# Hybrid decoder layer with a 64-expert MoE on one core: experts chosen by matched maxima, slot table by one-hot matmuls, routing weights as extra columns of the gathered rows

## The chip, the core and the metric

One core of a Trainium2 chip runs the whole layer for one sequence of 1024 tokens of width 1024. The metric is the device time of one execution in microseconds. Five engines run their own instruction streams and wait on semaphores: PE (matmuls), DVE (elementwise work), ACT (activations and copies), POOL (indirect DMAs and one subtraction for each block), SP (issues DMAs).

## The reference

The layer is a mixer (RG-LRU and differential attention, merged by gates) and then a mixture of experts. The change touches only the second part:

```python
scores = jax.nn.sigmoid((xf @ w_router).astype(jnp.float32))       # T x 64
choice = scores + e_bias
grp_score = lax.top_k(choice.reshape(T, 8, 8), 2)[0].sum(-1)        # best two of each group of 8
_, top_g = lax.top_k(grp_score, 4)                                  # 4 groups stay
choice = jnp.where(jnp.repeat(gmask, 8, axis=1), choice, -jnp.inf)
_, top_e = lax.top_k(choice, 8)                                     # 8 experts of each token
wts = take_along_axis(scores, top_e); wts = wts / (wts.sum(-1) + 1e-20) * 2.5
...
# tokens sorted by expert, each expert padded to blocks of 128 slots; for each block:
xb = x_pad[tok]
hb = jax.nn.silu(xb @ w1_e[e]) * (xb @ w3_e[e])
yb = (hb @ w2_e[e]) * wt[:, None]
acc.at[tok].add(yb)
...
shared = (jax.nn.silu(xf @ w1_s) * (xf @ w3_s)) @ w2_s              # the shared expert, all tokens
```

## The kernel before

The instruction order of each engine is written out by hand. Tokens stand in 8 tiles of 128 (`t`, `TT = 8`). After the mixer the normalized rows `h2t` go to DRAM (`h2d`, 1152 rows of 1024 floats) and, turned, to `hT`. Then come three stages.

**Routing.** PE computes the router's logits, ACT their sigmoid `sco`. DVE finds the chosen experts: `max` over each group of 8 (64 instructions), `max` and `max_index` over group scores and over experts, and then one-hot tables `oh` of 128 x 8 x 64 for each tile, whose sum over the 8 choices is the 0/1 matrix `M` (L1808, L1811). PE turns `M` into ranks inside each expert by multiplying it with a triangle and with ones, in plain fp32 (L1047), and into counts (L1050). DVE makes the weights, the block count of each expert, the block ends `pend` and each choice's slot number `slots` (L1833 to L1845), and then the block table `tbf` / `tbi` (expert, buffer parity, load counts of each block, up to L1864). POOL scatters (token, weight) of each choice to the table in DRAM with 64 indirect DMAs (L712). SP reads the table back (L586), writes the block table to DRAM and reads it back as one row `tbrow` (L588, L590). PE turns the slot table (L1063), and ACT copies it to `tokT` (tokens of each block, one column a block) and `wtT` (weights).

**Shared expert.** PE does, for each tile, up (`shared_up`, L1025, 8 fp32 matmuls of 512 columns), a turn of the hidden block (L1020) and down (L1032). It runs `shared_up` of tiles 0 and 1 before the ranks. The `down` of tile t waits for the copy of tile t-1's result by ACT and DVE (`yd`, L1871), which on DVE stands behind the whole routing arithmetic for tile 0. SP stores the results to `acc` (L583).

**Routed experts.** The kernel runs 101 blocks for these inputs. In a loop of two blocks `g` a turn: POOL gathers 128 rows of `h2d` for block g+3 (`gather`: copy of the index column, L717, and indirect DMA, L718), PE turns them, ACT rounds them (`xTh`), DVE subtracts to get the remainder (`xTl`, `rows_rest`), and likewise for the weights (`W13h` by ACT, `W13l` by DVE in four parts, `W2h` by ACT, `W2l` half by DVE, half by POOL, L734). PE multiplies in three passes (L767 to L769). ACT takes the sigmoid, DVE multiplies twice (`hidden_block`, L1904 and L1906), ACT copies the result out and scales it by `wtT` (L1425), POOL adds it to `acc` by an indirect DMA (L727). The expert weights are double buffered: 3 MB an expert, loaded by SP. DVE's order for one block is `hidden_rest`, `down_rest`, two parts of `up_rest`, `hidden_block`, `rows_rest`, the other two parts. `value_load` reads a number from `tbrow` into a register of the engine's queue; `hold` waits for a semaphore and counts one up itself.

Of the kernel before, what the change touches and what calls it, by code (L numbers as in the profile page):

```python
# [13 lines left out]
P = 128  # L14
# [5 lines left out]
HD = 64  # L20
# [16 lines left out]
def layer(nc, a, out):  # L37
# [6 lines left out]
    with ctx:  # L44
# [72 lines left out]
        xTh = at("xTh", TMP + 24, [P, KT, P], f32r)  # L117
        xTl = at("xTl", TMP + 28, [P, KT, P], f32r)
        sgr = at("sgr", TMP + 40, [P, FE])
        hbr = at("hbr", TMP + 41, [P, FE])  # L120
        hTh = at("hTh", TMP + 42, [P, FT, P], f32r)
        hTl = at("hTl", TMP + 43, [P, FT, P], f32r)
# [4 lines left out]
        xg = at("xg", TMP + 16, [P, 2, D])  # L127
        yo = at("yo", TMP + 32, [P, 2, D])
        wr = at("wr", TMP + 40, [P, KT, NE])
        M = at("M", TMP + 42, [P, TT, NE])  # L130

        oh = at("oh", 48, [P, TT * TOP, NE])
        oh2 = at("oh2", 32, [P, TT * TOP, NE])
        sco = at("sco", TMP + 16, [P, TT, NE])
        cho = at("cho", TMP + 18, [P, TT, NE])
        pos = at("pos", TMP + 20, [P, TT, NE])
        g8 = at("g8", TMP + 22, [P, TT * NG, 8])
        gm4 = at("gm4", TMP + 24, [P, TT, TOPG, NG])
# [3 lines left out]
        tab = at("tab", TMP + 44, [P, P, 2])  # L142
# [7 lines left out]
        wtT = at("wtT", CON + 1, [P, P])  # L150
# [72 lines left out]
        tbi = small("tbi", 4, i32)  # L223
# [4 lines left out]
        tbrow = small("tbrow", 4 * P, i32, parts=1)  # L228

# [113 lines left out]
        s_blocks_stored = sem("s_blocks_stored")  # L343
# [176 lines left out]
        def _(sp):  # L520
# [56 lines left out]
            sp.wait_ge(s_slot, 1)  # L577
            for b in range(2):
                expert_up(b, b)
            for t in range(TT):  # L580
# [4 lines left out]
            sp.wait_ge(s_sct, 16 * TT * TOP)  # L585
            sp.dma_start(tab[:, :, :], tabd.rearrange("(g s) c -> g s c", s=P)).then_inc(s_table_loaded, 16)  # L586
            sp.wait_ge(s_blocks_ready, 2)
            sp.dma_start(tbd, tbi[:, :]).then_inc(s_blocks_stored, 16)  # L588
            sp.wait_ge(s_blocks_stored, 16)
            sp.dma_start(tbrow[:, :], tbd.rearrange("(o g) c -> o (g c)", o=1)).then_inc(s_blocks_loaded, 16)  # L590
# [35 lines left out]
        def _(pool):  # L626
# [58 lines left out]
            lp(pool.iota(io64[:, :], [[1, NE]], base=0, channel_multiplier=0, allow_small_or_imprecise_dtypes=True),  # L685
               wait=False)
            lp(pool.iota(ioP[:, :], [[0, 1]], base=0, channel_multiplier=1, allow_small_or_imprecise_dtypes=True),
               wait=False)
            lp(pool.iota(thr[:, :], [[P, 8]], base=P, channel_multiplier=0, allow_small_or_imprecise_dtypes=True),
               wait=False)  # L690
            pv = pairs[:, :].rearrange("p (t k c) -> p t k c", t=TT, k=TOP)
            for t in range(TT):
                lp(pool.iota(pv[:, t, :, 0], [[0, TOP]], base=t * P, channel_multiplier=1,
                             allow_small_or_imprecise_dtypes=True), wait=False)

            lp(pool.iota(tab[:, :, 0], [[1, P]], base=T, channel_multiplier=0, allow_small_or_imprecise_dtypes=True),
               wait=False)

            lp(pool.iota(tokT[:, P:P + 2], [[0, 2]], base=T, channel_multiplier=1), wait=False)
            lp(pool.memset(tab[:, :, 1], 0.0))  # L700
            pool.dma_start(tabd.rearrange("(g s) c -> g s c", s=P), tab[:, :, :]).then_inc(s_tb0, 16)
# [35 lines left out]
            pool.wait_ge(s_table_copied, 2)  # L737
            pool.wait_ge(s_blocks_ready, 2)
            pool.wait_ge(s_blocks_loaded, 16)
# [6 lines left out]
            pool.wait_ge(s_rows_turned, 1)  # L746
            gather(2, 0)
            pool.wait_ge(s_rows_turned, 2)
            gather(3, 1)
# [31 lines left out]
        def _(pe):  # L781
# [262 lines left out]
            pe.wait_ge(s_M, TT)  # L1044
            for t in range(TT):
                for j in range(t + 1):
                    pe.matmul(PS[:, 0, t * NE:(t + 1) * NE], (tri if j == t else ones)[:, :], M[:, j, :],  # L1047
                              start=(j == 0), stop=(j == t))
            for j in range(TT):
                last = pe.matmul(PS[:, 1, 0:NE], ones[:, :], M[:, j, :], start=(j == 0), stop=(j == TT - 1))  # L1050
            last.then_inc(s_rk, 1)
            for t in range(TT):
# [7 lines left out]
            pe.wait_ge(s_table_loaded, 16)  # L1060
            pe.wait_ge(s_blocks_ready, 1)
            for c in range(2):
                pe.transpose(PS[:, c, 0:P], tab[:, :, c], ident[:, :]).then_inc(s_table_turned, 1)  # L1063
            pe.wait_ge(s_table_copied, 2)
            pe.wait_ge(s_blocks_loaded, 16)
# [51 lines left out]
        def _(act):  # L1117
# [250 lines left out]
            act.wait_ge(s_table_turned, 2)  # L1368
            act.activation(tokT[:, 0:P], PS[:, 0, 0:P], ACT.Copy).then_inc(s_table_copied, 1)
            act.activation(wtT[:, :], PS[:, 1, 0:P], ACT.Copy).then_inc(s_table_copied, 1)  # L1370
            act.wait_ge(s_table_copied, 2)
# [6 lines left out]
            act.wait_ge(s_blocks_loaded, 16)  # L1378
# [89 lines left out]
        def _(dve):  # L1468
# [292 lines left out]
            dve.wait_ge(s_pool_step, 5 + 13 + 1)  # L1761
# [8 lines left out]
            tiles = range(TT)  # L1770

            def each(op, ns=tiles):

                for n in ns:
                    lr(op(n), wait=False)
                lr.wait()

            def eight(buf, t):
                return buf[:, 8 * t:8 * t + 8]


            dve.wait_ge(s_sco, 1)
            each(lambda t: dve.tensor_tensor(cho[:, t, :], sco[:, t, :], ebias[:, :], ALU.add))
            each(lambda n: dve.max(g8[:, n, :], cho[:, n // NG, n % NG * 8:n % NG * 8 + 8]), range(TT * NG))
            lr(dve.tensor_tensor(gs[:, :], g8[:, :, 0], g8[:, :, 1], ALU.add))
            each(lambda t: dve.max(eight(gv, t), eight(gs, t)))
            each(lambda t: dve.max_index(eight(gi, t), eight(gv, t), eight(gs, t)))
            lr(dve.tensor_copy(gif[:, :], gi[:, :]))
            each(lambda t: dve.tensor_tensor(gm4[:, t, :, :], over(io64[:, 0:NG], TOPG, True),
                                             over(gif[:, 8 * t:8 * t + TOPG], NG, False), ALU.is_equal))  # L1790
# [171 lines left out]
```

## Time and profile before

| | |
|---|---|
| median of 3 runs | 2618.25 us (2611.18 to 2619.2) |
| the profiled execution | 2607.63 us, its span 2606.0 us |
| busy shares of the span | PE 89%, DVE 64%, ACT 54%, POOL 32% |
| routed blocks | 101, one `sgr` instruction of L1904 each, from 1471.4 to 2549.6 us |
| routing and shared expert | from 1302.45 us (first DVE instruction on the scores) to 1463.62 us (first routed matmul) |

Read the shares as averages over stages with different limits: up to 1302 us the change touches nothing, between 1302 and 1464 us the chain goes through DVE, POOL and DMA, and from there to 2554 us through the routed loop.

### The profile page before, as it was taken

The page shows a single profiled execution, that of the slowest core. Times are in us where ns is not written, and L with a number is a line of the kernel's source. Part 1 is how long each engine was busy: PE and PEld are TensorE (multiplying, and loading weights), DVE is VectorE, ACT ScalarE, POOL GpSimd, SP SyncE. Part 2 cuts the span into 40 slices and gives each one's busy share as a digit, 9 for nine tenths or more (in the row PEclk, how much of TensorE's full clock was granted, in tenths as well). Part 3 has the DMA queues.
Part 4 walks back from the last instruction along what each step waited for, and adds up shares of the span by engine and source line. Part 5 has one row for each costly group of instructions (what it writes and reads, how often), then busy time and mean ns, then how long its engine had stood idle before and what let it go on. Part 6 is the DMA issues. An engine that isn't in the chain of part 4 may idle for free.

```text
span 2606.0 us, 41235 instructions
## 1 busy us (share of the span) xinstructions
PE 2311.8 (89%) x10796; PEld 1794.8 (69%) x10796; DVE 1658.7 (64%) x2228; ACT 1409.4 (54%) x2076; POOL 824.6 (32%) x661
## 2 busy tenths in 40 slices
PE   4999999999999989989779488899999998988992
PEld 3777888987777768844644376777777777776771
DVE  6567212025455441542381488899999989988995
ACT  5168211136666551003301377788888878877883
POOL 1000000000000001000107365666676666666662
PEclk7999999999999999999679799999999999999996
DMA  6111123101011016650303389969799799899985
GB/s 245 55 47 43 50 73 112 34 25 41 33 41 57 33 54 263 224 190 10 114 8 115 100 274 359 348 157 289 211 280 332 210 295 310 269 298 327 286 263 176
DMA packets 292142, 433.31 MB, mean 166 GB/s; under 512 B 12931, under 2 KB 232348, under 8 KB 291773
## 3 DMA queue, kind: packets, MB, share of 16 engines
q1 hardware_dynamic: 247628, 268.90, 29.7%
q0 software_dynamic: 44224, 163.27, 22.6%
q8 instruction: 50, 0.82, 0.1%
q14 instruction: 32, 0.25, 0.0%
q10 hardware_dynamic: 208, 0.07, 0.0%
HBM read 353.35 MB, written 79.37 MB: 166 GB/s over the span
## 4 chain that ended last, share of the span: by engine, by line
PE 56%; DVE 11%; issue 10%; DMA 9%; ACTq 5%; ACT 4%; POOL 3%; DVEq 2%; SPq 0%; POOLq 0%
PE PS L767 14%; PE PS L769 13%; PE PS L768 13%; DMA W<-in_w_e_dram 7%; PE PS L974 4%; DVE W13l L1732 4%; PE PS L878 3%; PE PS L928 2%; POOL slot_table_dram L712 2%; ACTq L517 2%; ACTq L513 2%; ACT W13h L1396 2%; PE PS L906 1%; PE PS L829 1%; PE PS L1014 1%
## 5 line engine op out<-in xcount | busy, mean ns | idle before, releaser
L1732 DVE TENSOR_TENSOR W13l<-W,W13h 128x1024 fp32r<-128x1024 f32 x408 | 560.3, 1411 | 64.7 <-ACT W13h L1396 64.4
L1396 ACT ACTIVATE W13h<-W 128x1024 fp32r x408 | 418.5, 1051 | 48.2 <-DMA W<-in_w_e_dram 37.1
L767 PE MATMUL PS<-W13h,xTh 128*128 128x512 f32 x808 | 326.4, 404 | 85.2 <-DVE xTl L1732 84.9
L734 POOL TENSOR_TENSOR W2l<-W,W2h 128x1024 fp32r<-128x1024 f32 x101 | 281.3, 2785 | 135.9 <-ACT W2h L1405 133.3
L767 PE MATMUL PS<-hH,Wh 128*128 128x512 f32 x768 | 317.2, 413 | 6.4 <-DVE hL L1533 6.1
L769 PE MATMUL PS<-W13h,xTl 128*128 128x512 f32 x808 | 318.3, 394 | 0.0
L768 PE MATMUL PS<-W13l,xTh 128*128 128x512 f32 x808 | 317.7, 393 | 0.0
L769 PE MATMUL PS<-hH,Wl 128*128 128x512 f32 x768 | 301.2, 392 | 0.0
L768 PE MATMUL PS<-hL,Wh 128*128 128x512 f32 x768 | 300.6, 391 | 0.0
L767 PEld LDWEIGHTS PS<-W13h,xTh 128*128 128x128 f32 x808 | 153.4, 190 | 134.6 <-issue 105.6
L1732 DVE TENSOR_TENSOR W2l<-W,W2h 128x1024 fp32r<-128x1024 f32 x101 | 237.7, 2354 | 0.5 <-issue 0.2
L1507 DVE TENSOR_TENSOR Wl<-Wraw,Wh 128x1024 fp32r<-128x1024 f32 x64 | 78.2, 1223 | 241.7 <-ACT Wh L1143 241.3
L727 POOL DMA_INDIRECT moe_sum_dram<-yo,sidx x101 | 178.0, 1762 | 116.5 <-POOL sidx L724 60.9
L1405 ACT ACTIVATE W2h<-W 128x1024 fp32r x202 | 203.0, 1053 | 9.4
L767 PEld LDWEIGHTS PS<-hH,Wh 128*128 128x128 f32 x768 | 144.6, 188 | 65.9 <-issue 31.0
L767 PE MATMUL PS<-W2h,hTh 128*128 128x512 f32 x404 | 169.2, 419 | 21.4 <-ACT yo L1425 12.9
L769 PEld LDWEIGHTS PS<-W13h,xTl 128*128 128x128 f32 x808 | 153.3, 190 | 33.6
L768 PEld LDWEIGHTS PS<-W13l,xTh 128*128 128x128 f32 x808 | 153.7, 190 | 29.2
L658 POOL DMA_DIRECT2D heads_hi_dram<-oTh x8 | 4.3, 533 | 515.6 <-ACT oTh L1284 515.6
L769 PEld LDWEIGHTS PS<-hH,Wl 128*128 128x128 f32 x768 | 144.7, 188 | 31.6
L768 PEld LDWEIGHTS PS<-hL,Wh 128*128 128x128 f32 x768 | 145.1, 189 | 27.2 <-issue 1.9
L769 PE MATMUL PS<-W2h,hTl 128*128 128x512 f32 x404 | 160.9, 398 | 0.0
(302 smaller groups left out, 4523.7 us busy)
## 6 DMA issues: line engine op xcount, KB each, us to landing
W<-in_w_e_dram SPq DMA_DIRECT2D x192, 1024.0 KB, 10.3
Wraw<-in_w_in_dram SPq DMA_DIRECT2D x56, 512.0 KB, 3.7
AW<-in_w_ada_dram POOLq DMA_DIRECT2D x12, 2048.0 KB, 13.5
XS<-in_x_dram SPq DMA_DIRECT2D x4, 1024.0 KB, 8.2
Wraw<-in_w_proj_rnn_dram SPq DMA_DIRECT2D x8, 512.0 KB, 3.7
gated_dram<-gateT POOLq DMA_DIRECT2D x8, 512.0 KB, 3.6
heads_hi_dram<-oTh POOLq DMA_DIRECT2D x8, 512.0 KB, 2.9
heads_lo_dram<-oTl POOLq DMA_DIRECT2D x8, 512.0 KB, 3.5
```

The source lines that it names most:

```text
L513: return eng.value_load(tbrow[0:1, ds(4 * g, 1)], min_val=0, max_val=1)
L727: pool.indirect_dma_start(acc, bass.IndirectOffsetOnAxis(sidx[:, b:b + 1], 0), yo[:, b, :], None, compute_op=ALU.add).then_inc(ro["st"], 16)
L734: pool.tensor_tensor(W2l[1][:, :], W2[:, ds(par, 1), 1, :].rearrange("p o n -> p (o n)"), W2h[:, 1, :].bitcast(fp32), ALU.subtract).then_i ...
L767: pe.matmul(dst, lh, rh, start=first, stop=False)
L768: pe.matmul(dst, lh, rl, start=False, stop=False)
L769: return pe.matmul(dst, ll, rh, start=False, stop=last)
L878: last = pe.matmul(pair(c)[:, n0:n1], QK[h % 2][c * HD:(c + 1) * HD, 0, qt * P:(qt + 1) * P], QK[h % 2][c * HD:(c + 1) * HD, 1, n0:n1], st ...
L974: last = pe.matmul(PS[:, 2 * p + half, :], MG[:, k, t * P:(t + 1) * P], W[:, :, k, :], start=(k == 0), stop=(k == KT - 1))
L1396: act.activation(W13h[:, b, 2 * c:2 * c + 2, :], W13[:, ds(par, 1), 2 * c:2 * c + 2, :].rearrange("p o k n -> p (o k) n"), ACT.Copy)\
L1405: act.activation(W2h[:, f, :], W2[:, ds(par, 1), f, :].rearrange("p o n -> p (o n)"), ACT.Copy)\
L1507: dve.tensor_tensor(Wl[:, r % 2, :, :], Wraw[:, t % 4, :, :], Wh[:, r % 2, :, :].bitcast(fp32), ALU.subtract).then_inc(s_lo, 1)
L1732: dve.tensor_tensor(out_, whole, exact.bitcast(fp32), ALU.subtract).then_inc(s, 1)
```

## The change

The routing arithmetic is rewritten so that no index is ever made. The two best of each group of 8 come from pairwise maxima and minima over all tiles at once (11 instructions in the place of 64 `max` and an add). `match_replace` overwrites the 8 largest values of a row with a very low one, and a comparison then gives `M`; in f32r, since PE now multiplies it so. The ranks take 8 matmuls in the place of 36. The weight matrix `wd` (128 x 8 x 64, zero where not chosen) is stored behind the rows of `h2d`, which are now 1088 floats wide.

The slot table is no longer scattered. Slots are split into a block number and a place in the block; for each choice DVE makes two one-hot rows, `ohg` (the block) and `ohs` (the place, times the token number less 1024), and PE sums their products over all 64 choices into one 128 x 128 table (`table`, between the shared tiles 1 to 4). ACT adds 1024 and writes `tokT`. The block table is turned by 4 small matmuls and copied to `tbrow`. The weight of a row is taken in the loop: `rows_rest` reads the block's expert into a register and copies the one column `xg[:, b, D + e]` to `wcol`, and `hidden_block` multiplies by it; the scaling on ACT is dropped, and POOL's next gather into the buffer waits for that copy. The first expert loads no longer wait for the slots.

```diff
-            each(lambda n: dve.max(g8[:, n, :], cho[:, n // NG, n % NG * 8:n % NG * 8 + 8]), range(TT * NG))
...
+            lr(dve.tensor_tensor(hi4, c3[:, :, 0:4], c3[:, :, 4:8], ALU.max), wait=False)
...
-            each(lambda t: dve.tensor_tensor(hot(t), over(io64[:, :], TOP, True), over(eight(idxf, t), NE, False),
-                                             ALU.is_equal))
-            for t in tiles:
-                dve.tensor_reduce(M[:, t, :], hot(t).rearrange("p k e -> p e k"), AX.X, ALU.add).then_inc(s_M, 1)
+            tiles(lambda t: dve.match_replace(chr_[:, t, :], eight(v8, t), cho[:, t, :], -3e38))
+            dve.tensor_scalar(flat(M), flat(chr_), -1e38, None, ALU.is_lt).then_inc(s_M, 1)
...
+            def hot(t):
+                if t >= 2:
+                    dve.wait_ge(s_hot_used, t - 1)
+                for k in range(TOP):
+                    n = TOP * t + k
+                    lr(dve.tensor_scalar(ohg[:, t % 2, k, :], io128[:, :], slgf[:, n:n + 1], None, ALU.is_equal),
+                       wait=False)
+                    ins = dve.tensor_scalar(ohs[:, t % 2, k, :], io129[:, :], sll[:, n:n + 1], slv[:, n:n + 1],
+                                            ALU.is_equal, ALU.mult)
...
+            for t in range(2):
+                hot(t)
...
+                if 1 <= t <= 3:
+                    hot(2 * t)
+                    hot(2 * t + 1)
...
-            for t in range(TT):
-                for k in range(TOP):
-                    pool.indirect_dma_start(tabd, bass.IndirectOffsetOnAxis(slots[:, t * TOP + k:t * TOP + k + 1], 0),
-                                            pv[:, t, k, :], None).then_inc(s_sct, 16)
...
+            def table(t):
+                pe.wait_ge(s_hot, t + 1)
+                for k in range(TOP):
+                    last = pe.matmul(PS[:, 7, 0:P], ohs[:, t % 2, k, :], ohg[:, t % 2, k, :],
+                                     start=(t == 0 and k == 0), stop=(t == TT - 1 and k == TOP - 1))
...
-            def rows_rest(g):
+            def rows_rest(g, b):
+                e = dve.value_load(tbrow[0:1, ds(4 * g + 3, 1)], min_val=0, max_val=NE - 1)
                 for half in range(2):
                     hold(dve, s_xh, 2 * g + half + 1)
                     rest(xTl[:, 4 * half:4 * half + 4, :].rearrange("p k n -> p (k n)"), PS[:, half, :],
...
+                    hold(dve, ro["hb"], g - 1)
+                    dve.tensor_copy(wcol[:, b:b + 1], xg[:, b, ds(D + e, 1)]).then_inc(s_wcol, 1)
...
                 hold(dve, ro["t"], g + 1)
-                dve.tensor_tensor(hbr[:, :], sgr[:, :], PS[:, 2 + b, FE:2 * FE], ALU.mult).then_inc(ro["hb"], 1)
+                hold(dve, s_wcol, g + 1)
+                stt(out=hbr[:, :], in0=sgr[:, :], scalar=wcol[:, b:b + 1], in1=PS[:, 2 + b, FE:2 * FE],
+                    op0=ALU.mult, op1=ALU.mult).then_inc(ro["hb"], 1)
...
                     hold(pool, s_rows_turned, g + 2)
+                    hold(pool, s_wcol, g + 2)
                     gather(g + 3, j)
...
-                act.activation(yo[:, b, :], pair(2), ACT.Copy, scale=wtT[:, ds(g, 1)]).then_inc(ro["ya"], 1)
+                act.activation(yo[:, b, :], pair(2), ACT.Copy).then_inc(ro["ya"], 1)
```

**DVE in the routed loop, before.** From the two multiplications of one block to the register loads at the start of the next. ISA rows and REGISTER_ALU rows are work of the engine's queue; TENSOR_LOAD is a `value_load`.

```order
L1904 TENSOR_TENSOR sgr<-sgr,PS 128x256
L1906 TENSOR_TENSOR hbr<-sgr,PS 128x256
L503 ISA
L1732 TENSOR_TENSOR xTl<-PS,xTh 128x512
L503 REGISTER_ALU
L1732 TENSOR_TENSOR xTl<-PS,xTh 128x512
```

**The same place after.**

```order
L1949 TENSOR_TENSOR sgr<-sgr,PS 128x256
L1952 SCALAR_TENSOR_TENSOR hbr<-sgr,wcol,PS 128x256
L1935 ISA
L1935 TENSOR_LOAD tbrow
L1935 ISA x2
L506 ISA
L1751 TENSOR_TENSOR xTl<-PS,xTh 128x512
L506 REGISTER_ALU
L1751 TENSOR_TENSOR xTl<-PS,xTh 128x512
L1944 ISA
L1944 COPY wcol<-xg 128x1
```

Between `hbr` and the first `xTl` now stands a register load with its register work, and behind the second `xTl` a copy of one element a partition.

**PE from the router's end to the third shared tile, before** (`shared_up` of two tiles, ranks, counts, then turn, down, turn, up).

```order
L1025 MATMUL PS<-WT,hT 128x512 x16
...
L1047 MATMUL PS<-M,tri 128x64
L1047 MATMUL PS<-M,ones 128x64 x7
L1047 MATMUL PS<-M,tri 128x64
L1050 MATMUL PS<-M,ones 128x64 x8
L1020 MATMUL PS<-ident,hb 128x128 x2
L1032 MATMUL PS<-W2s,hbT 128x512 x4
L1020 MATMUL PS<-ident,hb 128x128 x2
L1025 MATMUL PS<-WT,hT 128x512 x8
L1032 MATMUL PS<-W2s,hbT 128x512 x4
```

**The same place after.**

```order
L1022 MATMUL PS<-WT,hT 128x512 x16
L1044 MATMUL PS<-M,tri_r 128x512
L1047 MATMUL PS<-M,ones_r 128x448
...
L1047 MATMUL PS<-M,ones_r 128x64
L1050 MATMUL PS<-M,ones_r 128x64 x8
L1017 MATMUL PS<-ident,hb 128x128 x2
L1029 MATMUL PS<-W2s,hbT 128x512 x4
L1017 MATMUL PS<-ident,hb 128x128 x2
L1022 MATMUL PS<-WT,hT 128x512 x8
L1029 MATMUL PS<-W2s,hbT 128x512 x4
L1058 MATMUL PS<-ohg,ohs 128x128 x16
```

The ranks are fewer and wider, and 16 one-hot matmuls follow the `down` of each of the tiles 1 to 4.

## Rows read from the trace of the kernel before

**Rows 1.** Busy time by stretch: shared expert, and routed loop from first to last `sgr`

```profile
core 0: us, PE busy (x) PEld busy (x) DVE busy (x) ACT busy (x) POOL busy (x), PEclk, DMA share, GB/s
1349.00:1434.00 85.00, 75.73 (x181) 33.80 (x180) 26.29 (x68) 9.15 (x22) 52.03 (x54) 0.93 0.28 94
1471.43:2549.64 1078.21, 969.78 (x4597) 784.19 (x4595) 997.89 (x1003) 864.32 (x1105) 707.58 (x498) 0.99 0.90 277
```

**Rows 2.** Timeline of DVE in the routing stage (start, us, operation)

```profile
1302.45 1.17 DVE L1783 TENSOR_TENSOR cho<-sco,ebias 128x64 f32<-128x64 f32 x8 [31.48 <-ACT sco L1357]
...
1323.33 7.44 DVE L1811 TENSOR_REDUCE M<-oh 128x64 f32<-128x512 f32 x8 [0.15 <-DVE oh L1808]
...
1349.90 0.23 DVE L1833 COPY nbk<-PS 128x64 f32<-128x64 f32 x1 [4.66 <-PE PS L1050]
...
1364.87 0.25 DVE L1847 TENSOR_SCALAR posab<-pend,ioP 128x64 f32<-128x64 f32 x1
...
1369.73 0.68 DVE L1871 COPY yo<-PS 128x512 f32<-128x512 f32 x1
```

**Rows 3.** Timeline of PE in the routing and shared stage

```profile
1301.47 16.33 PE L1025 MATMUL PS<-WT,hT 128*128 128x512 f32 x32
...
1346.25 3.62 PE L1050 MATMUL PS<-M,ones 128*128 128x64 f32 x16
...
1370.51 5.66 PE L1032 MATMUL PS<-W2s,hbT 128*128 128x512 f32 x8 [7.28 <-issue]
...
1431.73 1.88 PE L1032 MATMUL PS<-W2s,hbT 128*128 128x512 f32 x4
...
1463.62 0.76 PE L767 MATMUL PS<-W13h,xTh 128*128 128x512 f32 x1 [2.45 <-DVE xTl L1732]
```

**Rows 4.** The 64 scatters, by group (busy, mean ns, idle before)

```profile
L712 POOL DMA_INDIRECT slot_table_dram<-pairs,slots x64 | 62.1, 970 | 108.4 <-DVE slots L1845 89.2 <-issue 19.2
```

**Rows 5.** Timeline of ACT, its first routed instruction

```profile
1454.75 3.90 ACT L1396 ACTIVATE W13h<-W 128x1024 fp32r x4 [3.31 <-issue]
```

**Rows 6.** DMA issues of the shared results (count, size, us to landing)

```profile
moe_sum_dram<-yo SPq DMA_DIRECT2D x8, 512.0 KB, 2.9
```

**Rows 7.** Timeline of DVE, one block of the routed loop

```profile
2003.96 0.41 DVE L1904 TENSOR_TENSOR sgr<-sgr,PS 128x256 f32<-128x256 f32 x1
2004.52 0.42 DVE L1906 TENSOR_TENSOR hbr<-sgr,PS 128x256 f32<-128x256 f32 x1
2004.86 1.28 DVE L1732 TENSOR_TENSOR xTl<-PS,xTh 128x512 fp32r<-128x512 f32 x2
2006.06 2.35 DVE L1732 TENSOR_TENSOR W13l<-W,W13h 128x1024 fp32r<-128x1024 f32 x2
...
2008.65 1.22 DVE L1732 TENSOR_TENSOR W2l<-W,W2h 128x1024 fp32r<-128x1024 f32 x1
2009.79 4.57 DVE L1732 TENSOR_TENSOR W13l<-W,W13h 128x1024 fp32r<-128x1024 f32 x2
2014.28 0.41 DVE L1904 TENSOR_TENSOR sgr<-sgr,PS 128x256 f32<-128x256 f32 x1
```

**Rows 8.** Timeline of POOL, the same block

```profile
2008.64 3.50 POOL L734 TENSOR_TENSOR W2l<-W,W2h 128x1024 fp32r<-128x1024 f32 x1 [0.49 <-ACT W2h L1405]
2012.09 1.18 POOL L724 COPY sidx<-tokT 128x1 int32 x1
...
2016.92 1.55 POOL L718 DMA_INDIRECT xg<-h_dram,idxb  x1 [0.83 <-POOL idxb L717]
```

**Rows 9.** All register loads from `tbrow` on DVE's queue (ns min/median/max)

```profile
L513 DVEq TENSOR_LOAD <-tbrow x203: 302/315/1491, 1452.8 to 2552.2; - x102
```

**Rows 10.** One register load in the chain: first piece, load, last piece

```profile
2005.63 0.06 DVEq L513
...
2005.72 0.32 DVEq L513
...
2006.30 0.02 DVEq L513
```

**Rows 11.** All `sgr` instructions of the loop, and who waited for weights, 1600 to 2560 us

```profile
L1904 DVE TENSOR_TENSOR sgr<-sgr,PS x101: 405/408/423, 1471.4 to 2549.6; 128x256 f32<-128x256 f32 x101
...
ACT W13h L1396 <- DMA W<-in_w_e_dram: 25.0, 14, 5.8
```

**Rows 12.** Nearest rows for the new one-hot work: DVE 128x128 tensor_scalar, PE 128-column matmuls

```profile
1157.61 3.22 DVE L1724 TENSOR_SCALAR dg<-ident,rows_c 128x128 f32<-128x128 f32 x16 [0.16 <-DVE rows_c L1717]
...
2012.09 1.03 PE L1072 MATMUL PS<-ident,xg 128*128 128x128 f32 x8
```

More of the change, by code:

```diff
@@ L116, in layer @@
         W2l = [at("W2l0", TMP + 8, [P, D], f32r), at("W2l1", TMP + 44, [P, D], f32r)]
[L117 to L122, printed above, removed]
+        xTh = at("xTh", TMP + 24.5, [P, KT, P], f32r)
+        xTl = at("xTl", TMP + 28.5, [P, KT, P], f32r)
+        sgr = at("sgr", TMP + 40.5, [P, FE])
+        hbr = at("hbr", TMP + 41.5, [P, FE])
+        hTh = at("hTh", TMP + 42.5, [P, FT, P], f32r)
         W2s = at("W2s", 112, [P, FT, D])
@@ L1043, in _ @@
                 shared_up(t)
[L1044 to L1048, printed above, removed]
+            pe.wait_ge(s_M, 1)
+            one = ones_r[:, :]
+            m8 = M[:, :, :].rearrange("p t e -> p (t e)")
+            pe.matmul(PS[:, 0, :], tri_r[:, :], m8, start=True, stop=False)
+            for j in range(TT - 1):
+                n = TT - 1 - j
+                pe.matmul(PS[:, 0, (j + 1) * NE:], one, M[:, j, :].rearrange("p (o e) -> p o e", o=1)
+                          .broadcast_to([P, n, NE]), start=False, stop=(j == TT - 2))
             for j in range(TT):
-                last = pe.matmul(PS[:, 1, 0:NE], ones[:, :], M[:, j, :], start=(j == 0), stop=(j == TT - 1))
+                last = pe.matmul(PS[:, 1, 0:NE], one, M[:, j, :], start=(j == 0), stop=(j == TT - 1))
             last.then_inc(s_rk, 1)
+            def table(t):
+                pe.wait_ge(s_hot, t + 1)
+                if t == 0:
+                    pe.wait_ge(s_sco, 1)
+                for k in range(TOP):
+                    last = pe.matmul(PS[:, 7, 0:P], ohs[:, t % 2, k, :], ohg[:, t % 2, k, :],
+                                     start=(t == 0 and k == 0), stop=(t == TT - 1 and k == TOP - 1))
+                last.then_inc(s_hot_used, 1)
             for t in range(TT):
@@ L1059, in _ @@
                 down(sh, t, t % 2, lambda f, half: W2s[:, f, half * HALF:(half + 1) * HALF])
[L1060 to L1065, printed above, removed]
+                if 1 <= t <= 4:
+                    table(2 * t - 2)
+                    table(2 * t - 1)
+                if t == 4:
+                    pe.wait_ge(s_blocks_ready, 1)
+                    for c in range(4):
+                        last = pe.matmul(PS[0:1, 1, c * P:(c + 1) * P], tbf[:, c:c + 1], ident[:, :], start=True,
+                                         stop=True)
+                    last.then_inc(s_rows_turned_tb, 1)
+            pe.wait_ge(s_table_copied, 1)
+            pe.wait_ge(s_blocks_ready, 2)
+            pe.wait_ge(s_blocks_loaded, 1)
             np_ = pe.value_load(pendi[0:1, NE:NE + 1], min_val=1, max_val=NBLK // 2 - 1)
@@ L1760, in _ @@
             dve.wait_ge(s_ld, 48)
-            dve.wait_ge(s_pool_step, 5 + 13 + 1)
+            dve.wait_ge(s_pool_step, 6 + 9)
+            dve.wait_ge(s_h2p, 48)
             def over(ap, n, last):
@@ L1768, in over, with tiles @@
                 return ap.rearrange("p (m o) -> p m o", o=1).broadcast_to([P, m, n])
[L1770 to L1775, printed above, removed]
+            def tiles(op):
+                for t in range(TT):
+                    lr(op(t), wait=False)
                 lr.wait()
@@ L1779, in eight, with flat @@
                 return buf[:, 8 * t:8 * t + 8]
+            def flat(buf):
+                return buf[:, :, :].rearrange("p t e -> p (t e)")
+            lr(dve.tensor_copy(tri_r[:, :], tri[:, :]), wait=False)
+            lr(dve.tensor_copy(ones_r[:, :], ones[:, :]), wait=False)
             dve.wait_ge(s_sco, 1)
-            each(lambda t: dve.tensor_tensor(cho[:, t, :], sco[:, t, :], ebias[:, :], ALU.add))
-            each(lambda n: dve.max(g8[:, n, :], cho[:, n // NG, n % NG * 8:n % NG * 8 + 8]), range(TT * NG))
@@ L1785, in _ @@
[L1785 to L1790, printed above, removed]
-            each(lambda t: dve.tensor_reduce(eight(gmk, t), gm4[:, t, :, :].rearrange("p k g -> p g k"), AX.X, ALU.add))
@@ L1803, in hot2 @@
[L1803 to L1811 removed]
+            lr(dve.tensor_tensor(cho[:, :, :], sco[:, :, :], over(ebias[:, :], TT, True), ALU.add))
@@ new lines, in _ @@
+            c3 = cho[:, :, :].rearrange("p t (g n) -> p (t g) n", g=NG)
+            hi4, lo4 = top_a[:, 0, :, :], top_a[:, 1, :, :]
+            hi2, lo2, mid2 = (top_b[:, j, :, :] for j in range(3))
+            lr(dve.tensor_tensor(hi4, c3[:, :, 0:4], c3[:, :, 4:8], ALU.max), wait=False)
+            lr(dve.tensor_tensor(lo4, c3[:, :, 0:4], c3[:, :, 4:8], ALU.min))
+            lr(dve.tensor_tensor(hi2, hi4[:, :, 0:2], hi4[:, :, 2:4], ALU.max), wait=False)
+            lr(dve.tensor_tensor(mid2, hi4[:, :, 0:2], hi4[:, :, 2:4], ALU.min), wait=False)
```

212 lines of the change are left out of this document (116 added, 96 removed).

## The prediction

> **What bounds the kernel now.** I read the busy times by stretch first. In the routed loop, from the first `sgr` to the last, DVE is busy 997.9 of 1078.2 us, more than PE (969.8), with the DMA share at 0.90 [rows 1]. So this stage, 41% of the time, has DVE as its first suspect. The timeline of one block settles it: DVE's instructions stand back to back, from `sgr` at 2003.96 to the next at 2014.28, a period of 10.32 us without a gap worth a name [rows 7]. In that period one subtraction pair of `W13l` takes 4.57 us where the other takes 2.35; the extra 2.2 us lie beside POOL's `W2l` of 3.50 us, which started at 2008.64 [rows 7, 8]. The two take turns; that is part of the 10.32.
>
> 101 blocks make 100 periods in 1078.2 us [rows 1, 11], 10.78 each, so about 46 us over 100 periods of 10.32 are blocks that wait for something else. That is mostly expert weights: from 1600 to 2560 us alone ACT waited 14 times for them, up to 5.8 us [rows 11]. DVE is idle 80 us in all, so in roughly a dozen blocks there is cover for more DVE work, and in the other 88 there is none. PE's granted clock is 0.99 there, the 2.4 GHz level.
>
> Second, the stage ahead of it. The reader is to see a chain: scores at 1302.45, `M` done at 1330.77 [rows 2], while PE had finished its two shared ups at 1317.80 and stood until `M` came; ranks and counts until 1349.87 [rows 3]; DVE from 1349.90 to the copy of the first shared tile at 1369.73 [rows 2], for which PE waited 7.28 us before its second down at 1370.51 [rows 3]; shared expert to 1433.61. Then nothing on PE until 1463.62 [rows 3], since 64 scatters of POOL (62.1 us busy, 19.2 between them [rows 4]) and two trips through DRAM end later than the shared expert.
>
> **The change, part by part, ahead of the loop.**
>
> `M`: the new arithmetic is some 20 instructions over all tiles and 4 groups of 8 short ones. Counting 0.7 us for a 128x512 operation (DVE's two 128x512 `xTl` took 1.28 [rows 7]), half and quarter of that for the smaller, 0.15 each for the groups of 8, I get about 12.5 us, so `M` at 1315. Its cover is PE's work until 1317.80 [rows 3]; over 15.3 us it would cost.
>
> Ranks and counts: 16 matmuls with 2816 columns in all. At the rate of the routed stage's first matmuls, 512 columns in 0.43 to 0.76 us [rows 3], that is 2.4 to 4.2 us; I take 3 (1320.8). Bounds: 1.3 from twice that rate, 19 from the old code.
>
> DVE from there to the copy of tile 0: the counts, slots and their splitting are 14 instructions of 0.2 to 0.7 us and 8 of 0.15, with a short wait behind each, 7.4 us by count. Then 32 one-hot rows for tiles 0 and 1: 16 such instructions took 3.22 [rows 12], so 6.4. Then the block table as before, 1364.87 to 1369.73, 4.9 [rows 2]. Sum 18.7 where it was 19.8 [rows 2]. So PE's second down begins 19.5 after the counts where it was 20.6: 1340.3 and not 1370.5. **30.2 us saved.**
>
> The rest of the shared expert took 63.1 us [rows 3]. Into it go 64 one-hot matmuls; 8 turns of 128 columns took 1.03 us [rows 12], so 8.3 (bounds 7 and 15), and 4 small ones, 1. DVE's 6.4 us of one-hot rows in the tiles 1, 2 and 3 fit beside PE's 10 us a tile (DVE was busy only 26.3 of 85 us [rows 1]). If they did not, each microsecond over would be paid three times. End: 1412.7.
>
> The tail: the first routed matmul came 30.0 us after the shared expert's end. Now the table is ready during tile 4 and the gathers land early. What is left is the last copy and its store (0.7 + 0.4 + 2.9 to landing [rows 6]), the reads of registers (2, since ACT waited 3.31 there, part of it for the table [rows 5]), and 8.9 from ACT's first `W13h` at 1454.75 to the first matmul [rows 3, 5]. 14.9, so 1427.6. **Saved ahead of the loop: 36.0 us.** Stores of `wd` and the earlier expert loads lie in a time when the queues are nearly idle (DMA share 0.28 [rows 1]): nothing.
>
> **In the loop, on DVE.** Three things enter each block.
> - The register load between `hbr` and `xTl`. In the row of the chain such a load, with its register work, runs from 2005.63 to 2006.32, 0.69 us [rows 10]; the load itself has a median of 0.315 [rows 9]. Before, `xTl` started 0.34 after `hbr`, ahead of its end [rows 7], so the queue was just in time; nothing is left to hide the load. +0.69.
> - A second `hold` between `sgr` and `hbr`: +0.1 (two such pieces stand in the 0.34 above).
> - `wcol`, one element a partition: 0.1 back to back; bounds 0 and 0.3.
>
> Together 0.89 us a block; ends 0.6 (the load partly beside `hbr`, 0.42) and 1.2. Over 100 periods 89 us. Behind `xTl` waits PE, whose next up begins with it, and behind that ACT's sigmoid and the next `sgr`, so the delay is passed on; there DVE's later work waits too.
>
> What absorbs it: a block that waits for weights hides its own 0.9 and that of the block or so before it. A dozen such events with two blocks each: -21 us. The gathered rows are 256 B wider, 3.3 MB in all; at 277 GB/s [rows 1] 12 us of DMA, felt only where DMA is the limit, +2. ACT's output without scale saves nothing, since ACT is busy 864 of 1078 us.
>
> On this load the Trainium skill (DMA: Bandwidth & Descriptors, Latency and other measured facts) gives a `tensor_load` a floor of about 600 ns. The trace has half of it. By the page the block would cost 0.29 more and the total 23 us more.
>
> POOL: its gather now waits for `wcol`, some 2 us behind the turned rows. Its `W2l` then starts about 2 us later in DVE's period: wcol at 2006.95 in the old frame, index copy, gather of 1.55 [rows 8], `W2l` at about 2010.7. That is still while DVE has `W13l` to do, so the turn of 2.2 us is taken as before. The rows themselves are needed two blocks later: nothing.
>
> **Sum.** 2607.6 - 36.0 + 89 - 21 + 2 = 2641.6 for the profiled execution. The runs' median is 10.6 above that execution; I keep the offset and say 2652.
>
> **Rivals** (on the runs' scale).
> - *A, the turn with POOL vanishes: faster.* Were POOL's `W2l` to start 1.3 us later still, it would run beside `sgr`, `hbr` and `xTl`, which read PSUM, and not beside `W13l`. DVE gets 2.2 us back, and the period is then held by the chain `xTl`, up, sigmoid, `sgr`, `hbr`, about 10.3, as now. The loop costs 0 and the time is 2618 - 36 + 2 = 2584. For it: POOL's instructions do become later. Against: it waits for DVE each block, so that its place is fixed at about 2010.7, and the point where it decides is 2012. Chance 0.16. The Trainium skill (SBUF — State Buffer, Who interferes with whom) has the same division, two SBUF inputs contend with a GpSimd read and one does not; 2.35 beside 4.57 us agrees.
> - *B, half of the load is hidden:* 0.45 a block, 45 - 12 + 2 - 36 = -1: 2617. Chance 0.13.
> - *D, POOL becomes the bound.* The gather's wait pushes `W2l` and the add behind it so far that PE's down waits: POOL's chain of a block is about 10.5 to 11; if it is over 12, 1.7 us a block, +170 - 30 - 36: 2722. Chance 0.05.
> - *E, the front gives only half*, since one-hot work on DVE or PE is twice as dear (PE 15, DVE 12.8 a tile and late): 2652 + 18 = 2670. Chance 0.07.
>
> **Numbers.** My forecast C has 0.59; its own range is 2628 (0.6 a block) to 2685 (1.2). The whole range 2598 to 2690 leaves out most of A, and D. A difference under 0.3% can't be told from none here. Faster: A and part of B, 0.21. Same (2610 to 2626): 0.08. Slower: 0.71.
>
> **What would show it.** After: first routed matmul near 1427; `xTl` about 1.0 us behind `hbr`'s start, with a gap on DVE; the period of a full block 11.2; fewer and shorter waits of ACT for weights; loop from first to last `sgr` about 1148. I am wrong if the period stays at 10.3 (A), if POOL's idle time vanishes (D), or if the gap is under half a microsecond (B).

## The result and the profile after

| | before | after |
|---|---|---|
| median | 2617.5 us (4 runs, 2611.2 to 2619.2) | 2635.0 us (4 runs, 2633.8 to 2635.9) |
| the profiled execution | 2607.6 us | 2633.8 us |
| first routed matmul | 1463.6 | 1421.6 |
| first to last `sgr` | 1078.2 | 1145.0 |

The ratio is 1.0071 with a 95% interval of 1.0054 to 1.0088: slower by 0.7%. The two profiled executions differ by 26.2 us: 42.0 gained ahead of the loop, 66.8 lost in it, and 1.4 lost in the short pieces ahead of the first `sgr` and behind the last. In the medians it is 17.5 us, since the profiled execution of the kernel before lies 9.9 us under its median and that of the changed kernel 1.2.

Busy time by stretch, as in [rows 1]: the shared expert, from the ranks to the first routed matmul, and the loop.

```profile
core 0: us, PE busy (x) PEld busy (x) DVE busy (x) ACT busy (x) POOL busy (x), PEclk, DMA share, GB/s
1300.00:1423.00 123.00, 100.09 (x307) 50.57 (x306) 66.65 (x266) 17.10 (x33) 3.06 (x6) 0.92 0.12 46
1429.80:2574.80 1145.00, 982.55 (x4597) 786.80 (x4596) 1037.31 (x1103) 859.10 (x1105) 750.72 (x498) 0.98 0.85 264
```

The work of PE and ACT in the loop is the old one within 13 us. DVE has 39 us more busy time and 27 us more idle time than before. So I look for the lost time on DVE.

Timeline of PE ahead of the loop, against [rows 3]:

```profile
1299.52 15.49 PE L1022 MATMUL PS<-WT,hT 128*128 128x512 f32 x32
1314.44 0.79 PE L1044 MATMUL PS<-M,tri_r 128*128 128x512 f32 x1
1315.07 1.05 PE L1047 MATMUL PS<-M,ones_r 128*128 128x448 f32 x7
1315.96 1.06 PE L1050 MATMUL PS<-M,ones_r 128*128 128x64 f32 x8
...
1337.19 5.14 PE L1029 MATMUL PS<-W2s,hbT 128*128 128x512 f32 x8 [8.49 <-issue]
1341.77 2.30 PE L1058 MATMUL PS<-ohg,ohs 128*128 128x128 f32 x16
...
1404.23 3.67 PE L1029 MATMUL PS<-W2s,hbT 128*128 128x512 f32 x8 [0.94 <-ACT hbT L1369]
1407.74 1.04 PE L1088 MATMUL PS<-ident,xg 128*128 128x128 f32 x8
1421.61 0.76 PE L764 MATMUL PS<-W13h,xTh 128*128 128x512 f32 x1 [12.83 <-DVE xTl L1751]
```

Ranks and counts take 2.4 us behind the shared ups and wait for nothing. PE then stands 8.49 us, as it stood 7.28 before; the run with the later one-hot rows shows below that this is the wait for DVE's copy of tile 0. The wait of 30.0 us ahead of the first routed matmul has become 13.7, and the gathered rows are turned (L1088) the moment the shared expert ends.

Timeline of DVE in the loop, one block, against [rows 7]:

```profile
2006.02 0.42 DVE L1949 TENSOR_TENSOR sgr<-sgr,PS 128x256 f32<-128x256 f32 x1
2006.70 0.48 DVE L1952 SCALAR_TENSOR_TENSOR hbr<-sgr,wcol,PS 128x256 f32<-128x256 f32 x1 [0.26 <-DVE sgr L1949]
2007.65 1.29 DVE L1751 TENSOR_TENSOR xTl<-PS,xTh 128x512 fp32r<-128x512 f32 x2 [0.47 <-ACT xTh L1430]
2008.86 0.14 DVE L1944 COPY wcol<-xg 128x1 f32 x1
2008.92 2.35 DVE L1751 TENSOR_TENSOR W13l<-W,W13h 128x1024 fp32r<-128x1024 f32 x2
...
2011.52 1.21 DVE L1751 TENSOR_TENSOR W2l<-W,W2h 128x1024 fp32r<-128x1024 f32 x1
2013.05 4.17 DVE L1751 TENSOR_TENSOR W13l<-W,W13h 128x1024 fp32r<-128x1024 f32 x2 [0.32 <-ACT W13h L1415]
2017.14 0.41 DVE L1949 TENSOR_TENSOR sgr<-sgr,PS 128x256 f32<-128x256 f32 x1
```

`xTl` starts 0.95 us behind the start of `hbr`, where it was 0.34, and `hbr` 0.68 behind `sgr`, where it was 0.56. The block takes 11.12 us; the median over the 100 periods is 11.12 too, against 10.34 before. The register load of this block lies in that gap, just behind the start of `hbr` (ns min/median/max of one load, first and last start):

```profile
L1935 DVEq TENSOR_LOAD <-tbrow x1: 308/308/308, 2006.8 to 2006.8; - x1
```

The profile names ACT's `xTh` as what `xTl` waited for in this block. But of ACT's two halves,

```profile
2006.37 1.09 ACT L1430 ACTIVATE xTh<-PS 128x512 fp32r<-128x512 f32 x2 [0.49 <-PE PS L1088]
```

the first was done by about 2006.97, 0.68 us ahead of `xTl`, and in no block was it done less than that ahead of its `xTl`.

POOL in the same block, against [rows 8]:

```profile
2009.26 0.92 POOL L710 COPY idxb<-tokT 128x1 int32 x1 [1.83 <-DVE wcol L1944]
2011.01 1.14 POOL L711 DMA_INDIRECT xg<-h_dram,idxb  x1 [0.84 <-POOL idxb L710]
2012.16 2.84 POOL L727 TENSOR_TENSOR W2l<-W,W2h 128x1024 fp32r<-128x1024 f32 x1
```

The costliest groups of the page (busy, mean ns, idle before with its releaser), and all register loads of L1935 in DVE's queue, as in [rows 9]:

```profile
L1751 DVE TENSOR_TENSOR W13l<-W,W13h 128x1024 fp32r<-128x1024 f32 x408 | 651.1, 1635 | 25.4 <-ACT W13h L1415 25.3
L764 PE MATMUL PS<-W13h,xTh 128*128 128x512 f32 x808 | 330.1, 409 | 160.1 <-DVE xTl L1751 159.2
L1415 ACT ACTIVATE W13h<-W 128x1024 fp32r x408 | 418.2, 1051 | 29.7 <-DMA W<-in_w_e_dram 22.2
L710 POOL COPY idxb<-tokT 128x1 int32 (+1 forms) x104 | 92.4, 888 | 346.7 <-DVE wcol L1944 190.3
L1751 DVE TENSOR_TENSOR xTl<-PS,xTh 128x512 fp32r<-128x512 f32 x204 | 131.3, 686 | 47.5 <-issue 43.2
```

```profile
L1935 DVEq TENSOR_LOAD <-tbrow x102: 305/310/406, 1418.3 to 2575.6; - x102
```

DVE idles 47.5 us ahead of `xTl`, 43.2 of them for "issue": the profile shows nothing of another engine that it waited for, and in its own queue the load of L1935 stands. PE's up waits 159 us for `xTl`, where it was 85. ACT waits less for weights than before (22.2 us against 37.1), and POOL itself waits 347 us; neither looks like what ends the block.

**An account of the loop.** I sum, over the 100 periods, the distance from the start of each DVE operation to the start of the next one. "Weights part" is everything from the first operation behind `xTl` (and `wcol`) to the next `sgr`: `W13l`, `hTl`, `W2l`.

| us over 100 periods | before | after |
|---|---|---|
| from `sgr` to `hbr` | 55.8 | 66.8 |
| from `hbr` to `xTl` | 36.3 | 96.6 |
| `xTl` | 119.9 | 120.6 |
| `wcol` | - | 6.5 |
| weights part | 866.3 | 854.6 |
| sum | 1078.2 | 1145.0 |

### The profile page after: what moved, and what is told of

Read it like the earlier page. It is cut to its first block, busy times and chain, and to the rows that moved or that the text cites. A ratio compares the mean times of both kernels' runs of the same rounds, so it can differ in the third digit from the quotient of the medians.

```text
span 2631.9 us, 41888 instructions
## 1 busy us (share of the span) xinstructions
PE 2310.0 (88%) x10794; PEld 1786.5 (68%) x10794; DVE 1691.4 (64%) x2335; ACT 1405.1 (53%) x2076; POOL 804.4 (31%) x590
## 4 chain that ended last, share of the span: by engine, by line
PE 65%; DVE 11%; issue 10%; DMA 5%; DVEq 3%; ACT 3%; ACTq 2%; POOL 1%; SPq 0%; POOLq 0%
PE PS L764 17%; PE PS L766 15%; PE PS L765 15%; DVE W13l L1751 4%; PE PS L971 4%; PE PS L875 3%; PE PS L925 2%; DMA W<-in_w_e_dram 2%; PE PS L1022 2%; DVE xTl L1751 2%; DVEq L1935 2%; PE PS L903 1%; PE PS L1029 1%; DVE sgr L1949 1%; PE PS L826 1%
## 5 line engine op out<-in xcount | busy, mean ns | idle before, releaser
L1751 DVE TENSOR_TENSOR W13l<-W,W13h 128x1024 fp32r<-128x1024 f32 x408 | 651.1, 1635 | 25.4 <-ACT W13h L1415 25.3
L1415 ACT ACTIVATE W13h<-W 128x1024 fp32r x408 | 418.2, 1051 | 29.7 <-DMA W<-in_w_e_dram 22.2
L710 POOL COPY idxb<-tokT 128x1 int32 (+1 forms) x104 | 92.4, 888 | 346.7 <-DVE wcol L1944 190.3
L720 POOL DMA_INDIRECT moe_sum_dram<-yo,sidx x101 | 165.5, 1638 | 104.3 <-POOL sidx L717 84.8
L1751 DVE TENSOR_TENSOR W2l<-W,W2h 128x1024 fp32r<-128x1024 f32 x101 | 164.9, 1633 | 0.0
L1751 DVE TENSOR_TENSOR xTl<-PS,xTh 128x512 fp32r<-128x512 f32 x204 | 131.3, 686 | 47.5 <-issue 43.2
```

Source lines behind the costliest of these rows:

```text
L710: lq(pool.tensor_copy(idxb[:, b:b + 1], tokT[:, ds(g, 1)]))
L720: pool.indirect_dma_start(acc, bass.IndirectOffsetOnAxis(sidx[:, b:b + 1], 0), yo[:, b, :], None, compute_op=ALU.add).then_inc(ro["st"], 16)
L1415: act.activation(W13h[:, b, 2 * c:2 * c + 2, :], W13[:, ds(par, 1), 2 * c:2 * c + 2, :].rearrange("p o k n -> p (o k) n"), ACT.Copy)\
L1751: dve.tensor_tensor(out_, whole, exact.bitcast(fp32), ALU.subtract).then_inc(s, 1)
```

## The experiments

Two theories stand against each other. **L**: the register load ahead of `xTl`, with nothing left to hide it, is the greater part of the loop's loss. **P**: the loss comes from something else in the loop: POOL's new wait and where its `W2l` falls, the wider rows, or a wait for several semaphores. Ratios are to the kernel before, timed beside the run, with the 95% interval.

**The load moved.** The number is read behind the two `W13l` parts that stand before `hidden_block`, and only used in `rows_rest`.

```diff
                     up_rest(up_, g + 1, j, range(2))
+                    e = expert_column(g + 1)
                     hidden_block(g, 1 - j)
-                    rows_rest(g + 1, j)
+                    rows_rest(g + 1, j, e)
```

> The changed kernel, with the register load of the block's expert moved from between hbr and xTl to behind the two W13l parts that stand ahead of sgr, where DVE still works off a W13l that waits for POOL. Theory (the load empties DVE's queue there, 0.7 us a block): full blocks fall from 11.1 to about 10.4 us, the loop from first to last sgr from 1145 to about 1092, the time from 2635 to about 2580. Rival 1 (the dear part is POOL's gate, the wider rows or the copy, not the load): full blocks stay over 10.9, the time over 2620. Rival 2 (a load costs DVE's queue 0.7 us wherever it stands): no change, 2635.

2593.5 us, 0.9908 (0.9886 to 0.9930). DVE's timeline:

```profile
2001.36 0.41 DVE L1951 TENSOR_TENSOR sgr<-sgr,PS 128x256 f32<-128x256 f32 x1
2002.03 0.48 DVE L1954 SCALAR_TENSOR_TENSOR hbr<-sgr,wcol,PS 128x256 f32<-128x256 f32 x1 [0.26 <-DVE sgr L1951]
2002.42 1.28 DVE L1751 TENSOR_TENSOR xTl<-PS,xTh 128x512 fp32r<-128x512 f32 x2
...
2007.42 4.57 DVE L1751 TENSOR_TENSOR W13l<-W,W13h 128x1024 fp32r<-128x1024 f32 x2
```

The load of this block:

```profile
L1935 DVEq TENSOR_LOAD <-tbrow x1: 308/308/308, 2008.9 to 2008.9; - x1
```

It now runs while DVE works on the two `W13l` parts, which last until 2011.99; its cover is work that the queue has already handed over.

`xTl` follows `hbr` after 0.39 us. Between them lie 41.6 us in all instead of 96.6, so the load cost 55.0. The loop falls from 1145.0 to 1105.3, by 39.7: 15.8 of the 55.0 come back in the weights part. The median period is 10.61, not the 10.4 expected, and the time not 2580: the other additions weigh more than L gave them. L holds for 40 of the 66.8 us, the greater part.

**No load in the loop.** `rows_rest` takes column 0, so that the right weights are left out.

```diff
-                    rows_rest(g + 1, j)
+                    rows_rest(g + 1, j, 0)
```

> The changed kernel without the register load in the loop: wcol is copied from the fixed column of expert 0, so the routed weights are not those of the blocks; the copy, both holds and POOL's gate stay. Theory: full blocks 10.4 us, since 0.2 of the 0.8 us a block belongs to the second hold and the copy; the time about 2580. Rival 1 (gate, rows, copy are the cost): over 2620. It also says what the load costs where the run before has moved it: nothing, if the two agree.

2596.7 us, 0.9923 (0.9897 to 0.9948); loop 1105.2, period 10.60, account from `hbr` to `xTl` 41.6. Loop, period and account are those of the moved load, and the intervals of the two ratios overlap. So no cost of the load can be told in its new place.

**The loop without the additions.** No load, no `wcol`, no second `hold`, no wait of POOL for it, and so no routed weights; rows still 1088 wide.

```diff
-                    hold(pool, s_wcol, g + 2)
...
-                hold(dve, s_wcol, g + 1)
-                stt(out=hbr[:, :], in0=sgr[:, :], scalar=wcol[:, b:b + 1], in1=PS[:, 2 + b, FE:2 * FE],
-                    op0=ALU.mult, op1=ALU.mult).then_inc(ro["hb"], 1)
+                dve.tensor_tensor(hbr[:, :], sgr[:, :], PS[:, 2 + b, FE:2 * FE], ALU.mult).then_inc(ro["hb"], 1)
```

> The changed kernel with a loop that does nothing with the weights: no load, no copy of wcol, no second hold, no gate for POOL, and hbr by the plain multiplication; the routed weights are left out. The wider rows and the new front stay. Theory: full blocks 10.3 us as in the kernel before, the loop 1080, the time about 2570, which is the kernel before less 42 us of the front, less the rows' 2 us. Rival 1, wider rows part: full blocks at 10.5 or over, or more blocks that wait for weights, time over 2590.

2583.7 us, 0.9875 (0.9854 to 0.9896). The period is the old one, 10.34, but the loop 1093.2 and not 1080. All of the 15 us over the kernel before lie in the weights part (881.1 against 866.3), and ACT waits for weights longer than the 37.1 us of before:

```profile
ACT W13h L1412 <- DMA W<-in_w_e_dram: 55.6, 17, 6.1
```

Nothing is left of the loop's loss in a full block. Against the run without the load the loop is 12.0 us shorter; that is the price of the second `hold`, `wcol`, the longer `hbr` and POOL's wait together, and POOL's wait was not run alone. Between the profiled executions the shorter front gives 39.2 us (first routed matmul at 1424.4), of which 15.0 return in the loop. The medians differ by 31.0 us, which is 24.2 and the 7 us by which the profiled execution of the kernel before lies under its median of 2614.6 in these runs.

**The load alone, in the kernel before.** Its value is not used.

```diff
             def rows_rest(g):
+                e = dve.value_load(tbrow[0:1, ds(4 * g + 3, 1)], min_val=0, max_val=NE - 1)
```

> The kernel before, with only the register load put between hbr and xTl; its value isn't used. Theory: full blocks from 10.3 to 11.0 us, and with some of it taken by the blocks that wait for weights, +50 us: about 2667. Rival 1 (gate, rows or copy are the cost): 2617 to 2625.

2649.7 us, 1.0135 (1.0108 to 1.0162): the load makes the kernel slower with no other part of the change. The profiled execution, 2637.3 us, is the lowest of four that reach up to 2657.0, so what follows is of a low one. One block of DVE and its POOL row:

```profile
2006.96 0.42 DVE L1907 TENSOR_TENSOR hbr<-sgr,PS 128x256 f32<-128x256 f32 x1
2007.91 1.29 DVE L1732 TENSOR_TENSOR xTl<-PS,xTh 128x512 fp32r<-128x512 f32 x2 [0.53 <-issue]
...
2011.72 3.10 DVE L1732 TENSOR_TENSOR W2l<-W,W2h 128x1024 fp32r<-128x1024 f32 x1
2014.74 2.37 DVE L1732 TENSOR_TENSOR W13l<-W,W13h 128x1024 fp32r<-128x1024 f32 x2
```

```profile
2011.33 2.40 POOL L734 TENSOR_TENSOR W2l<-W,W2h 128x1024 fp32r<-128x1024 f32 x1 [2.45 <-ACT W2h L1405]
```

Again 0.95 us from `hbr` to `xTl`: 62.5 us more over the loop. But the loop grew by 31.4 only and the period to 10.69, not 11.0; 32.1 us come back in the weights part. The row could suggest that POOL's turn, now beside DVE's `W2l`, is the smaller one. Summed up, it is not: counting what each of the five weight subtractions of a block takes over the 1.21 us of an undisturbed one, DVE loses 194 us to turns in the kernel before and 193 here, though the longest of the five is `W2l` in 94 of 99 blocks instead of 54. What shrank are DVE's gaps: ahead of `W13l` from 41 to 20 us, ahead of `sgr` and `hTl` from 20 to 13. That is 28 of the 32. In this execution the load was half hidden by waits that were there anyway.

**The second wait turned round.** The load moved as above, and in `hidden_block` the wait for `wcol`, met long before, put ahead of the wait for `sgr`.

```diff
-                hold(dve, ro["t"], g + 1)
                 hold(dve, s_wcol, g + 1)
+                hold(dve, ro["t"], g + 1)
```

> e2_load_behind_weights with the two holds ahead of hbr swapped: the one on wcol, long fulfilled, is passed while sgr runs, and only the other stands between the two. Theory (a piece of the queue of 0.1 us stands there in each block and nothing hides it): full blocks from 10.6 to 10.5, -10 us, a ratio to the kernel before of 0.987. Rival (hbr is fed in time either way): no change from 0.991.

2589.1 us, 0.9897 (0.9878 to 0.9916). `hbr` is now back at 0.56 behind `sgr`:

```profile
2008.22 0.41 DVE L1951 TENSOR_TENSOR sgr<-sgr,PS 128x256 f32<-128x256 f32 x1
2008.78 0.48 DVE L1954 SCALAR_TENSOR_TENSOR hbr<-sgr,wcol,PS 128x256 f32<-128x256 f32 x1
```

The part from `sgr` to `hbr` falls from 66.9 to 55.8 us, the loop by 6.9 to 1098.4, the period to 10.45. A wait that is already met costs 0.11 us a block behind the last one that counts, and nothing ahead of it. In the times that can't be told: the ratio is 0.9897 where 0.987 was expected, and its interval overlaps that of the moved load alone.

**One-hot rows later.** DVE makes those of tiles 0 and 1 behind its copy of shared tile 0.

```diff
-            for t in range(2):
-                hot(t)
...
-                if 1 <= t <= 3:
+                if t <= 3:
```

> The changed kernel with one edit in the front: the one-hot rows of tiles 0 and 1 (32 instructions, 7.2 us) stand behind DVE's copy of the first shared tile and no longer ahead of it. Theory (PE's 8.49 us before its second down is a wait for that copy, which stands behind the routing arithmetic): that wait falls to about 1 us, the first routed matmul comes 6 to 7 us earlier, the time 2628. Rival (the table's matmuls or the hidden block of tile 2 then wait as long): nothing gained, 2635.

2634.3 us, 1.0070 (1.0054 to 1.0087): the time of the changed kernel. PE:

```profile
1317.75 0.79 PE L1044 MATMUL PS<-M,tri_r 128*128 128x512 f32 x1
...
1333.26 3.67 PE L1029 MATMUL PS<-W2s,hbT 128*128 128x512 f32 x8 [1.25 <-issue]
1336.83 1.11 PE L1058 MATMUL PS<-ohg,ohs 128*128 128x128 f32 x8
1340.45 1.68 PE L1058 MATMUL PS<-ohg,ohs 128*128 128x128 f32 x8 [2.51 <-DVE ohs L1875]
```

The wait of 8.49 us fell to 1.25, and 2.51 us stand anew at the second table. From the ranks to the end of the shared expert it is 89.3 us where it was 93.5: 4.2 gained. This execution's ranks began 3.3 us later than the other's, ahead of anything edited, so that little of it shows at the first routed matmul (1420.8), and the loop was 1149.2, longer by 4.2, of which 3.5 lie in the weights part. The ratio shows no gain; whether it is always the loop that takes it back, one profile can't say, and the last run speaks against it.

**Narrow rows.** As the loop without additions, with rows of 1024 floats and no store of `wd`; the routed weights are left out here too.

```diff
-        h2d = nc.dram_tensor("h2_dram", (T + P, D + NE), fp32, kind="Internal").ap()
+        h2d = nc.dram_tensor("h2_dram", (T + P, D), fp32, kind="Internal").ap()
```

> The loop that does nothing with the weights, as in e7_loop_bare, and now also with rows of 1024 floats: the weight columns are neither stored nor gathered; the routed weights are left out. In e7_loop_bare full blocks were back at 10.34 us, but the loop from first to last sgr took 1093 us and not 1078. Theory W (the 256 B more a row make the blocks that wait for weights more and longer): the loop falls back to about 1080, the time 10 to 13 us under e7_loop_bare's, a ratio to the kernel before of 0.983. Rival P (the extra waits come from another phase between the loads and the blocks, not from the rows): the loop stays at 1090 to 1095, the ratio at 0.987.

2579.8 us, 0.9863 (0.9841 to 0.9886); loop 1087.0. The ratio lies between the two expectations, and its interval overlaps that of the wide rows. In the profiles the weights part falls by 6.6 us, which leaves 8 of the 15 us unexplained by width, though ACT's wait for weights falls from 55.6 to 40.0 us, near the 37.1 of the kernel before. The width's price is not settled beyond "0 to 7 us", and the cause of the other 8 stays open.

**All that helped.** Load moved, waits turned round, one-hot rows later.

> The register load behind the weights, the swapped holds and the later one-hot rows together. If the three add up: e2's 0.991 less 10 us of the holds and less 6 us of the front, a ratio of about 0.985, or 2577 us where the kernel before has 2617. If DVE's savings in the front are given back in the first routed blocks: 0.987.

2585.3 us, 0.9879 (0.9860 to 0.9899): 1.2% faster than the kernel before and 1.9% faster than the change, with all its parts kept. Loop 1097.2, first routed matmul 1421.0. The 0.985 expected of three edits that add up was not reached; the swapped waits had given less than their 10 us. Against the kernel without the third edit (0.9897) the intervals overlap, but the two were timed beside each other: all five times here (2581.3 to 2586.1) lie below all five there (2587.2 to 2590.8), the medians by 3.8 us. The profiles have a place for it: from the ranks to the first routed matmul 103.0 us instead of 107.6, and a loop that is 1.2 us shorter and not longer. So the later one-hot rows very likely gain 4 us here, which does not fit the run above, where they gained none.

Put together from one profile each, the loop's 66.8 us are: 39.7 for the load where it stood, 6.9 for the order of the waits, 5.2 for `wcol`, the longer `hbr` and POOL's wait, and 15.0 that stay without any of them.

## Why the prediction was right, and where it was off

It said slower, 2652 us; measured 2635, inside its own range of 2628 to 2685 for that case, but the slowdown is 17.5 us where about 34 was forecast. The mechanism is the one it named: a register load at a place of DVE's queue where nothing covers it. Step by step:

- *Ahead of the loop*: 36.0 forecast, 42.0 found. Of the 6.0, 2.0 were there before the change has a say: PE's shared ups began at 1299.52, not at 1301.47 as in [rows 3]. In the other five profiles with this same front (moved load, no load, the two bare loops, turned waits) they began at 1301.07 to 1302.48, and the first routed matmul came at 1424.4 to 1425.8; there the gain is 37.8 to 39.2, so 3 to 4 of the 42 were luck of this execution. The second down at 1337.19 is a further 1.2 better. DVE's part was 19.3 us from the counts to the copy (forecast 18.7), the ranks 2.4 (forecast 3). From there to the end of the shared expert 70.7 (forecast 72.4), with 9.2 for the one-hot matmuls (forecast 8.3); the tail 13.7 (forecast 14.9). All but DVE's part and the one-hot matmuls gave a little more than forecast.
- *`M` at 1315*: it came at 1311.9, covered by PE until 1314.4.
- *The load*: +0.69 was the wrong size. The account says 0.60 from `hbr` to `xTl`. 0.55 of it is the load; the other 0.05 is about what `hbr` itself grew by (0.48 us with three inputs, 0.42 with two), which the forecast left out.
- *Second `hold`* +0.1: 0.11. *`wcol`* +0.1: 0.065. Sum 0.79 a block where 0.89 stood.
- *Absorbed*: -21 forecast, -12 found in the weights part. The prediction took only waits, and these gave more than it said: DVE's gaps shrank from 41 to 17 us ahead of `W13l` and from 16 to 7 ahead of `sgr`. But it took the turn with POOL as unchanged, and that grew by 20 us.
- *POOL*: `W2l` at about 2010.7 in the old frame means 6.2 behind `hbr`; it starts 5.5 behind it (2012.16 less 2006.70). "The turn of 2.2 us is taken as before" is where the step was inexact: before it was 1.96 us on average (194 us in 99 blocks), and 2.2 or more, as in the block that the prediction read, in only 43 of them. After it is 2.16 (214 us), and 2.2 or more in 84 of 99.
- *The loop in sum*: 70 forecast, 66.8 measured. The additions were put 10 us too high and what absorbs them 9 us too high, so this closeness is partly luck; the +2 for the wider rows lies in the 0 to 7 us that the runs leave open.
- *From the profiled execution to the runs*: the largest miss. The forecast for the profiled execution was 2641.6, measured 2633.8. The 10.6 us kept on top belonged to one low execution of the kernel before and did not carry over; the changed kernel's execution is 1.2 us from its median. That is 9.4 of the 17 us by which 2652 was too high.

The rivals. *A*, the turn vanishes: no, it is 20 us greater. *B*, half of the load hidden: not in the change, but it is what happened when the load came alone, in the kernel before. *D*, POOL as the bound: no, POOL waits 190 us for `wcol` ahead of its index copy, and PE's down waits only 8.0 us in all for its `W2l`. *E*, the front halved: no. The Trainium skill (DMA: Bandwidth & Descriptors, Latency and other measured facts) puts a `tensor_load` at about 600 ns at least; here its median is 310 ns, and the measurement decides. Only with the register work around it does the gap that it leaves, 0.55 us, come near the page's figure.

## What to carry to other kernels

Where an engine's queue is only just ahead of the engine, a read of a register, or a wait that has long been met, opens a gap ahead of the next instruction (here 0.55 and 0.11 us a block), and other waits hide a part of it at best. Put the read where the engine still has work that was handed over before, and the wait that counts last in the row. A gain ahead of a loop may not arrive in full: of 39 us, 15 came back in the bare loop, and only up to 7 of them are explained. And before an offset between a profiled execution and its median is carried over to another kernel, look where that execution lies among its runs.

## What the runs showed that was not expected

- What a register load costs is set by its place. The same 0.31 us load opens a gap of 0.55 us a block between `hbr` and `xTl`, and costs nothing that can be told (2593.5 against 2596.7 us without it) where the queue reads it while DVE is busy with two subtractions of 2.35 us or more.
- The slack that hides such a load is not fixed. The kernel before took back 32 of 62 us, the changed kernel 16 of 55, in one profile each.
- DVE's turn with POOL moves between `W2l` and `W13l` from block to block and costs about the same in either (2.07 and 2.21 us, medians of 54 and 45 blocks of the kernel before). The Trainium skill (SBUF — State Buffer, Who interferes with whom) has contention where DVE has two SBUF inputs; both places are of that kind, which agrees. `hTl`, which has one input in PSUM, takes 0.41 to 0.43 us in all the 77 blocks of the kernel before in which it overlaps POOL's `W2l`. `xTl`, `sgr` and `hbr` overlap it in no block of the changed kernel, so the price that rival A gives was not put to the test.
- 16 matmuls in f32r gave the ranks and counts in 2.4 us; the plain fp32 ones with more instructions had ended 19 us behind `M` [rows 2, 3].
